# Two transformer layers in fp32 on one core: head preparation in ten slots, modulation tiles dealt anew, the output projection begun inside attention

### What does this kernel compute?

```python
def _layer(x, g_pre, g_post, w_in, a_qn, a_kn, b_qn, b_kvn, w_uq, w_ukv, rpb, w_out, row, col):
    h = _rms_norm(x, g_pre)
    proj = jnp.einsum('bsd,de->bse', h, w_in)
    (a_q, a_k, a_v, a_g, b_cq, b_ckv, b_kr, b_g,
     c_q, c_k, c_v, c_g) = jnp.split(proj, split_points, axis=-1)
    qa = _rope_axial(_rms_norm(a_q.reshape(B, S, A_HEADS, HEAD_DIM), a_qn), row, col)   # 8 heads of 128
    ka = _rope_axial(_rms_norm(a_k.reshape(B, S, A_KV_HEADS, HEAD_DIM), a_kn), row, col) # 2 heads
    o_a = _dense_block_attention(qa, ka, va).reshape(B, S, A_HEADS * HEAD_DIM) * jax.nn.silu(a_g)
    cq = _rms_norm(b_cq, b_qn)              # latents: queries 512 wide, keys and values 256 wide
    qb = jnp.einsum('bsr,re->bse', cq, w_uq)
    ckv = _rms_norm(b_ckv, b_kvn)
    kv = jnp.einsum('bsr,re->bse', ckv, w_ukv)
    ...
    o_b = _dense_block_attention(q_full, k_full, vb).reshape(B, S, B_HEADS * B_V) * jax.nn.silu(b_g)
    o_c = _neighbourhood_attention(qc, kc, vc, rpb).reshape(B, S, C_HEADS * HEAD_DIM) * jax.nn.silu(c_g)
    y = jnp.einsum('bse,ed->bsd', jnp.concatenate([o_a, o_b, o_c], axis=-1), w_out)
    return x + _rms_norm(y, g_post)

# second_block, from the condition c alone:
mod = (jax.nn.silu(c) @ w_ada[l] + b_ada[l]).reshape(B, 6, 1, D)
```

### What does the change do?

The head preparation, which took slots 1 to 8 of the 24 feature-major units, takes slots 1 to 10, cut into smaller pieces. Four modulation tiles of a layer move from the feature-major projection into the last two groups of the token-major one, and the rest is dealt out over slots 11 to 23, two at a time in three of them. The first unit of the output projection has its low half and its first operand quarter made in attention rounds 2 and 3; TensorE runs 8 of its 24 matmuls in round 6 and 5 in round 7. ScalarE makes the high halves of the first two units at other points of the rounds. The latents' results `qnT`, `qpT` and `vB` move to other, free memory.

```diff
@@ -77,7 +77,7 @@
...
-ADA_TM, ADA_FM, ADA_ATT, ADA_WO = 20, 20, 2, 16
+ADA_TM, ADA_FM, ADA_ATT, ADA_WO = 24, 16, 2, 16
 ADA_LAYER = ADA_TM + ADA_FM + ADA_ATT + ADA_WO
...
@@ -94,6 +94,7 @@
...
 PLACE = (3, 2, 0, 1)
+EARLY = (8, 13)
 TM_END = B_KR + 64 - (TM_G - 1) * 512
...
@@ -147,7 +148,7 @@
 FM_SLOTS = FM_G * R
-FM_MODS = [()] * 8 + [(a,) for a in range(8)] + [(8 + 2 * a, 9 + 2 * a) for a in range(4)] + [(16 + a,) for a in range(4)]
+FM_MODS = [()] * 11 + [(a,) for a in range(4)] + [(4, 5), (6,), (7, 8), (9,), (10, 11)] + [(12 + a,) for a in range(4)]
 assert len(FM_MODS) == FM_SLOTS and sum(map(len, FM_MODS)) == ADA_FM
@@ -263,12 +264,12 @@
...
         cqT, ckvT = area(WH + 2560, 4, SEQ), area(WH + 3584, 2, SEQ)
-        qnT, qpT = area(WL, 4, SEQ), area(WL + 1024, 4, SEQ)
+        qnT, qpT, vB = PT[:, :, 512:1024], PT[:, :, B_CQ:B_CQ + 512], PT[:, :, 0:512]
+        qn_heads, qp_heads = [q.rearrange("p t (h q) -> p t h q", h=2) for q in (qnT, qpT)]
         knT, kpT = area(WL + 2048, 4, SEQ), area(WL + 3072, SEQ)
...
         nbias = area(HH + 4096, 4, T, SEQ)
-        vB = area(HH + 6144, T, 512)
         qpe, qpe2 = area(HH + 7168, T, 4, 64), area(HH + 7680, T, 4, 64)
...
@@ -474,25 +475,28 @@
...
-            def rows_group(g, n, pair, cols=512, use=None, layer=None, after_first=None, place=(0, 1, 2, 3)):
-                pe.wait_ge(tm_free, n + 1)
+            def rows_slice(g, s, pair, cols, place, first, end):
+                for n in range(first, end):
+                    t, kk, j = n // 12, n // 3 % 4, n % 3
+                    tok, w, k = slice(t * P, (t + 1) * P), slice(kk * 512, kk * 512 + cols), 4 * place[s] + kk
+                    lhs, rhs = ((hh, wh), (hh, wl), (hl, wh))[j]
+                    last = mm(ps[:, 2 * pair + t, 0:cols], lhs[:, k, tok], rhs[:, s % 2, w], start=s == 0 and kk == 0 and j == 0,
+                              stop=s == R - 1 and kk == 3 and j == 2, skip_group_check=True)
+                return last
+            def rows_group(g, n, pair, cols=512, use=None, layer=None, after_first=None, place=(0, 1, 2, 3), begun=0):
+                if not begun:
+                    pe.wait_ge(tm_free, n + 1)
                 for s in range(R):
-                    if use is not None:
-                        operand_part(use, s)
-                    if layer is not None:
-                        norm_part(layer, s)
-                    split(g, s)
-                    for t in range(T):
-                        tok = slice(t * P, (t + 1) * P)
-                        for kk in range(4):
-                            w, k = slice(kk * 512, kk * 512 + cols), 4 * place[s] + kk
-                            first, end = s == 0 and kk == 0, s == R - 1 and kk == 3
-                            o = ps[:, 2 * pair + t, 0:cols]
-                            mm(o, hh[:, k, tok], wh[:, s % 2, w], start=first, stop=False)
-                            mm(o, hh[:, k, tok], wl[:, s % 2, w], start=False, stop=False)
-                            last = mm(o, hl[:, k, tok], wh[:, s % 2, w], start=False, stop=end)
-                    last.then_inc(unit_done, 1)
+                    if s or not begun:
+                        if use is not None:
+                            operand_part(use, s)
+                        if layer is not None:
+                            norm_part(layer, s)
+                        split(g, s)
+                    rows_slice(g, s, pair, cols, place, 0 if s else begun, 24).then_inc(unit_done, 1)
                     if after_first is not None and s == 0:
...
@@ -567,8 +571,8 @@
...
                             elif i == 2:
-                                mm(o, qnT[:, h, q], knT[:, h, :], start=True, stop=False)
-                                last = mm(o, qpT[0:64, h, q], kpT[0:64, :], start=False, stop=True)
+                                mm(o, qn_heads[:, h // 2, h % 2, q], knT[:, h, :], start=True, stop=False)
+                                last = mm(o, qp_heads[0:64, h // 2, h % 2, q], kpT[0:64, :], start=False, stop=True)
                             else:
...
@@ -624,6 +628,7 @@
...
+                gw = l * LAYER_G + (TM_G + FM_G + LAT_G)
                 for j in range(ROUNDS):
...
@@ -633,6 +638,13 @@
...
                     last.then_inc(t_full, 1)
+                    if j == ROUNDS - 2:
+                        pe.wait_ge(tm_free, l * TM_N + (TM_G + 1))
+                        operand_part(l, 0)
+                        split(gw, 0)
+                        rows_slice(gw, 0, 0, 512, PLACE, 0, EARLY[0])
+                    elif j == ROUNDS - 1:
+                        rows_slice(gw, 0, 0, 512, PLACE, EARLY[0], EARLY[1])
                     if j < ROUNDS - 2:
...
@@ -655,8 +667,7 @@
...
                 for i in range(WO_G):
-                    rows_group(l * LAYER_G + (TM_G + FM_G + LAT_G + i), l * TM_N + (TM_G + i), i % 2, use=None if i else l,
-                               place=PLACE)
+                    rows_group(gw + i, l * TM_N + (TM_G + i), i % 2, use=None if i else l, place=PLACE, begun=0 if i else EARLY[1])
                 keep_awake(40, 7)
@@ -1099,18 +1110,20 @@
...
                 for j in range(ROUNDS):
+                    if j == 2:
+                        high(gw0, 0).then_inc(hi_done, 1)
                     if j < ROUNDS - 2:
...
                         f(probT[j % 2], ps[:, 4:6, :], ACT.Copy).then_inc(pt_done, 1)
+                        if j == 2:
+                            act.wait_ge(o_done, ROUNDS * l + 2)
+                            act.sem_inc(act_passed, 1)
+                            high_heads(0)
+                        elif j == 3:
+                            next_high(gw0, 0)
                         exps(j + 2)
-                    if j == 2:
-                        high(gw0, 0).then_inc(hi_done, 1)
-                    elif j == 3:
-                        next_high(gw0, 0)
-                act.wait_ge(pv_full, ROUNDS * l + 6)
                 act.wait_ge(o_done, ROUNDS * l + 4)
                 act.sem_inc(act_passed, 1)
-                high_heads(0)
                 high_heads(1)
...
@@ -1606,18 +1619,20 @@
...
-            def rotate(dst, src, tmp, cos, sin, heads, half):
+            def swapped(src, tmp, sin, heads, half):
...
                     return a.rearrange("p h (a s n) -> p h a s n", a=2, s=2)
-                n = cos.shape[-1]
-                c3 = cos[:, None, :].to_broadcast([P, heads, n])
                 s5 = sin.rearrange("p (a s n) -> p a s n", a=2, s=2)
...
                 st.done()
-                st(tt(dst, src, c3, ALU.mult))
+            def rotate(dst, src, tmp, cos, sin, heads, half):
+                swapped(src, tmp, sin, heads, half)
+                st(tt(dst, src, cos[:, None, :].to_broadcast([P, heads, cos.shape[-1]]), ALU.mult))
                 st.done()
...
@@ -1658,17 +1673,20 @@
...
                     next_low(l * LAYER_G + (TM_G - 2 + j // R), j % R, TM_END if R - 1 <= j < 2 * R - 1 else 512)
-                    if j < R:
-                        modulation(l_ada + (TM_G // 2 - 1) * R, j)
-                def squares_of(t):
+                    modulation(l_ada + (TM_G // 2 - 1) * R, j)
+                def head_squares(t):
                     sq = (rot1, rot2)[t]
...
                     st(tt(sq, qk, qk, ALU.mult))
-                    cq, ckv = PT[:, t, B_CQ:B_CQ + 512], PT[:, t, B_CKV:B_CKV + 256]
+                    cq = PT[:, t, B_CQ:B_CQ + 512]
                     st(stt(junk[t], cq, 1.0, cq, ALU.mult, ALU.mult, accum_out=ssq[:, 20 + t:21 + t]))
...
+                def sums_of(t):
+                    sq = (rot1, rot2)[t]
+                    ckv = PT[:, t, B_CKV:B_CKV + 256]
                     st(stt(junk[t][:, 0:256], ckv, 1.0, ckv, ALU.mult, ALU.mult, accum_out=ssq[:, 22 + t:23 + t]))
...
@@ -1685,17 +1703,25 @@
...
-                def gains(t):
-                    qk = PT[:, t, 0:QK_HEADS * HD].rearrange("p (h d) -> p h d", d=HD)
-                    st(tt(rot1, qk, rsq[:, 10 * t:10 * t + 10].unsqueeze(2).to_broadcast([P, QK_HEADS, HD]), ALU.mult))
+                def heads_of(t):
+                    return PT[:, t, 0:QK_HEADS * HD].rearrange("p (h d) -> p h d", d=HD)
+                def scaled(t):
+                    st(tt(rot1, heads_of(t), rsq[:, 10 * t:10 * t + 10].unsqueeze(2).to_broadcast([P, QK_HEADS, HD]), ALU.mult))
                     st.done()
+                def gains():
                     st(tt(rot1[:, 0:8], rot1[:, 0:8], g_qk[:, l, 0, :].unsqueeze(1).to_broadcast([P, 8, HD]), ALU.mult))
...
+                def swap(t):
+                    swapped(rot1, rot2, c1("sin", T, HD)[:, t, :], QK_HEADS, 32)
                 def turn(t):
-                    qk = PT[:, t, 0:QK_HEADS * HD].rearrange("p (h d) -> p h d", d=HD)
-                    rotate(qk, rot1, rot2, c1("cos", T, HD)[:, t, :], c1("sin", T, HD)[:, t, :], QK_HEADS, 32).then_inc(qk_ready, 1)
```

(39 more changed lines are left out.)

### What did one profiled run look like?

How to read it: one execution, slowest core, us unless ns; L and a number is a source line. 1 busy time by engine, 2 the same in 40 slices (tenths; PEclk the granted TensorE clock), 3 DMA queues, 4 the chain that set the end, 5 groups by cost and what they waited for, 6 DMA issues and landing times.

```text
span 3057.9 us, 43944 instructions
## 1 busy us (share of the span) xinstructions
PE 2937.6 (96%) x16000; PEld 2487.5 (81%) x16000; DVE 2136.1 (70%) x2797; ACT 1306.8 (43%) x1638; POOL 332.3 (11%) x322
## 2 busy tenths in 40 slices
PE   6999999999999999999999999999999999999997
PEld 5888778888787888887888788888888888877786
DVE  5576666587666667687469688546885478888745
ACT  4343444343444334364445444444444444444343
POOL 0011001011001000120059700000000000000001
PEclk9999999999999999799999999999999999999999
DMA  7858276757376777337444555555545555445453
GB/s 281 283 212 293 113 278 216 279 211 270 137 276 236 251 289 284 142 112 247 174 156 167 178 179 178 180 193 190 179 172 185 192 181 177 178 176 176 171 192 137
DMA packets 99455, 620.59 MB, mean 203 GB/s; under 512 B 11024, under 2 KB 11152, under 8 KB 36752
## 3 DMA queue, kind: packets, MB, share of 16 engines
q1 hardware_dynamic: 70400, 509.88, 47.0%
q0 software_dynamic: 28944, 109.26, 10.0%
HBM read 616.99 MB, written 2.10 MB: 202 GB/s over the span
## 4 chain that ended last, share of the span: by engine, by line
PE 82%; DVE 7%; issue 3%; ACT 3%; POOL 2%; DMA 2%; DVEq 0%; POOLq 0%; SPq 0%; ACTq 0%
PE ps L513 24%; PE ps L863 17%; PE ps L515 12%; PE ps L492 6%; PE ps L494 6%; PE ps L493 6%; PE ps L903 6%; POOL wl L1513 2%; DVE wl L1580 2%; DMA aring<-in_ada 1%; ACT BIG L964 1%; ACT wh L964 1%; PE ps L830 1%; PE ps L654 1%; PE ps L708 1%
## 5 line engine op out<-in xcount | busy, mean ns | idle before, releaser
L964 ACT ACTIVATE wh<-ring 128x2048 fp32r<-128x2048 f32 (+1 forms) x499 | 897.1, 1804 | 1379.1 <-PE ps L515 725.8
L1580 DVE TENSOR_TENSOR wl<-ring,wh 128x2048 fp32r<-128x2048 f32 (+1 forms) x434 | 988.4, 2277 | 669.1 <-ACT wh L964 395.8
L513 PE MATMUL ps<-hhl,wh 128*128 128x512 f32 x3712 | 1320.0, 399 | 28.7 <-DVE wl L1580 15.2
L515 PE MATMUL ps<-hhl,wl 128*128 128x256 f32 x3712 | 1041.1, 280 | 0.0
L513 PEld LDWEIGHTS ps<-hhl,wh 128*128 128x128 f32 x3712 | 698.6, 188 | 195.8 <-DVE wl L1580 17.7
L515 PEld LDWEIGHTS ps<-hhl,wl 128*128 128x128 f32 x3712 | 703.4, 189 | 0.1
L492 PE MATMUL ps<-wh,hhl 128*128 128x512 f32 (+1 forms) x864 | 335.0, 388 | 7.2 <-DVE wl L1580 5.4
L494 PE MATMUL ps<-wh,hhl 128*128 128x512 f32 (+1 forms) x864 | 331.9, 384 | 0.0
L493 PE MATMUL ps<-wl,hhl 128*128 128x512 f32 (+1 forms) x864 | 331.8, 384 | 0.0
L1596 DVE SCALAR_TENSOR_TENSOR aring<-aring,BIG 128x1024 f32<-128x1024 f32 x192 | 233.7, 1220 | 25.6 <-DMA aring<-in_ada 23.9
L863 PE MATMUL ps<-wh,stage_h 128*128 128x512 f32 x760 | 203.5, 390 | 4.1 <-issue 1.9
(11 more groups left out here) (261 smaller groups left out, 2599.7 us busy)
## 6 DMA issues: line engine op xcount, KB each, us to landing
ring<-in_stream SPq DMA_DIRECT2D x480, 1024.0 KB, 4.8
aring<-in_ada POOLq DMA_DIRECT2D x192, 512.0 KB, 5.0
X<-in_x SPq DMA_DIRECT2D x1, 2048.0 KB, 11.8
BIG<-in_nbr_bias POOLq DMA_DIRECT2D x2, 1024.0 KB, 5.6
BIG<-in_g_post POOLq DMA_DIRECT2D x2, 1024.0 KB, 5.2
out<-X SPq DMA_DIRECT2D x4, 512.0 KB, 3.8
BIG<-in_decays POOLq DMA_DIRECT2D x2, 768.0 KB, 5.6
BIG<-in_cond SPq DMA_DIRECT2D x1, 1024.0 KB, 13.8
```

The lines of the kernel that those rows point to most:

```text
L513: mm(ps[:, 4 + c, :], wh[:, c % 2, w], hhl[:, k, :, :].rearrange("p a b -> p (a b)"), start=(k == 0), stop=False, skip_group_check=True)
L515: last = mm(ps[:, 4 + c, 0:SEQ], wl[:, c % 2, w], hh[:, k, :], start=False, stop=(k == KD - 1), skip_group_check=True)
L964: return nc.scalar.activation(o, i, func, **kw)
L1580: return tt(blocks(wl[:, c % 2, :], cols), blocks(ring[:, c, :], cols), blocks(wh[:, c % 2, :].bitcast(F32), cols), ALU.subtract)
```

### How fast was the old version?

| | |
|---|---|
| time, median of 3 runs (lowest to highest) | 3060.03 us (3059.24 to 3063.43) |
| the profiled execution: its time, its span | 3059.6 us, 3057.9 us |
| TensorE (PE) busy | 2937.6 us, 96% |
| VectorE (DVE) busy | 2136.1 us, 70% |
| ScalarE (ACT) busy | 1306.8 us, 43% |
| GpSimd (POOL) busy | 332.3 us, 11% |
| mean granted clock of TensorE | 0.987 of full speed |
| HBM traffic over the span | 202 GB/s |

### What was predicted before the run?

TensorE was taken to set the pace in the layers, halted where a VectorE slot outlasts its unit; 2 x (5 + 0.8 - 0.7 + 1) = 12 us, 3060 to 3048 us, range 3040 to 3056.

### Did it help?

About level: a run takes 0.33% less time than it did.

The changed kernel took 3051.66 us (median; 3043.56 to 3065.23), the kernel before 3061.01 us (3055.53 to 3073.72) in the same series, a ratio of 0.9967 with a 95% interval of 0.9957 to 0.9977: about 10 us, or 0.33%, faster. The profiled executions have spans of 3047.2 us and 3057.9 us, 10.7 us apart.

The account below looks back on a forecast made before the run.

Parts of the forecast that it names:

- The main cause: Feature-major projection, both layers: VectorE slots with gains and turn, 7.29 us against a unit of about 5.7, make TensorE wait.
- 5 us of waits: Feature-major projection: ten slots take back 5 us per layer of TensorE's 6.3 and 7.4 us waits on low halves.
- 0.8 us of clock: Feature-major projection: about 0.8 us per layer won from TensorE's granted clock, 0.93 before the change.
- the dealing of the tiles: Feature-major projection: dealing modulation tiles singly removes part of waits for paired transfers, 1.5 us at the end, within the 5.
- Tiles in the short units: Units of 320 columns, 3.5 us each: four more modulation tiles there arrive late and cost 0.7 us per layer.
- The early matmuls: Last attention rounds: thirteen matmuls end the output projection's first unit 3 us earlier; mostly longer wait at third, 1 us kept.
- one weight transfer fewer: Output projection, beside the first modulation tile's transfer: the expected source of the 1 us won per layer.

### Why was the prediction right, and where it was not?

I predicted 3048 us, 12 us faster, from the profile; 10 us were measured. That the sum came so close is luck: in the profiled executions the feature-major stages gave 16.1 us where I had put 11.6 us, and the attention and output stages took 2.5 us more where I had put 2 us less, so that two errors of 4.5 us cancelled.

**The main cause holds.** The gain is made in the feature-major stage of the two layers, where VectorE's slots had held TensorE. With the head preparation in ten slots and the tiles dealt anew, and nothing else changed, the kernel took 3047.79 us against 3063.11 us in its series, a ratio of 0.9954 (0.9939 to 0.9969). In the profiled executions the stage went from 144.9 us in either layer to 137.7 and 135.9 us with the full change. TensorE's waits for low halves there went from 6.3 and 7.4 us to 2.1 and 3.3 us, all of it at the stage's entry or just behind it.

**The gain of this stage was mis-sized.** I took back 5 us of waits and 0.8 us of clock a layer; the stage gave 7.1 and 9.0 us. Of these 5.0 and 6.6 us were idle time of TensorE (6.47 and 7.55 us before, 1.51 and 0.93 us after), and 2.2 and 2.4 us were its busy time (138.38 and 137.35 us before, 136.21 and 135.00 us after), at the same matmuls. So the clock is the term that was furthest off, and in the second layer the waits too. The busy times scatter from one execution to the next (133.4 to 138.0 us over ten such stages of five kernels, with a mean of 135.1 us), the idle times hardly (0.9 to 2.2 us, with a mean of 1.1 us). The stretch from 196 to 222 us of the first layer had a granted clock of 0.93 before and 1.00 after, where TensorE was busy without a break.

**The cause was named too narrowly.** I put nearly all of it to the slots of VectorE that hold the gains and the turn, 7.29 us long, and gave the dealing of the tiles only part of 1.5 us. The longest wait stood behind another slot: the second turn with a modulation tile behind it, 8.55 us from low halves to low halves, which cost TensorE 2.72 and 2.73 us in the two layers. I also took it that the tiles would be dealt singly, while three pairs remain. With the old slots put back and the new dealing kept, that slot had no tile and took 7.27 us, the wait behind it 1.35 us, and the stages took 138.7 and 138.8 us, still 6 us less than before; ten stages with both parts had a mean of 136.5 us. TensorE's idle time in a stage was 7.0 us before (mean of the layers), 3.9 us with the new dealing alone, 6.2 us with the new slots and twenty tiles behind them, and 1.1 us with both parts. With the new slots kept and the tiles counted as before (twenty of them in the thirteen slots left) VectorE waited 21.4 us for tiles in the first layer alone (6.1 us before), and the kernel took 3063.26 us, ratio 1.0005 (0.9994 to 1.0015). The two parts need each other: head preparation over ten slots leaves thirteen for the tiles, and these carry sixteen tiles but not twenty. How much each would bring with the other at its best stays open. The two undoings sum to more than the gain. In the return to twenty tiles a pair of tiles stands in the last slot and holds the next stage by 3.7 us. By its time the return to the old slots lost everything (3061.01 us, ratio 0.9999, 0.9981 to 1.0017) while in its trace the two layers are 5.2 us shorter than before, of 11.4 us with the full change, and the second block, which is the same code, took 8.7 us more than before.

**Tiles in the short units: right in kind.** For late transfers of the tiles that moved into the units of 320 columns I took 0.7 us off a layer; the stretch to the first feature-major unit grew by 0.6 and 1.6 us.

**The early matmuls: the step that failed.** I saw that the third unit of the output projection waits for low halves behind a modulation tile, that the tile is issued after the last attention round, and that most of the 3 us won ahead of it would turn into a longer wait; and then I gave 1 us a layer to one weight transfer fewer beside the tile. That 1 us is not there. In the first layer the tile took 7.1 us from issue to use before (373.83 to 380.92) and 7.1 us after (367.12 to 374.20), and the third unit starts 82.2 us behind the feature-major stage in both. In the second layer the tile was issued 71.7 us behind the feature-major stage in place of 73.3 us, but took 6.9 us to its use in place of 5.6 us, so the third unit starts after 82.0 us in place of 82.4 us. Over all kernels in which VectorE waits for this tile it took 6.8 to 7.1 us in seven of eight layers with the early matmuls and 5.6 to 6.1 us in five of six without them; why is not shown.

I also left out the clock. TensorE's wait grew from 1.97 to 4.79 us in the first layer and from 0.49 to 4.62 us in the second. In the first, two stretches of 8 us around it had a granted clock of 0.69 and 0.89 (0.85 and 0.93 before the change); in the second, the stage grew by 2.2 us, all of it behind the start of the third unit. With the thirteen matmuls taken out, and all else kept, the wait was 1.05 us in the first layer, the clock there 1.00, and the attention and output stages of the two layers took 333.8 us in place of 339.0 us. Of these 5.2 us, 4.7 lie behind the start of the third unit (91.9 - 89.7 in the first layer, 82.9 - 80.3 in the second), where both kernels run the same matmuls. So in the profiled executions the early matmuls do not merely win nothing: they cost 5.2 us against the same kernel without them. Against the kernel before, which lost clock in its first layer too, the stages are only 2.5 us longer. The times do not settle it (3049.86 us without them, ratio 0.9954, 0.9930 to 0.9978, against 0.9967, 0.9957 to 0.9977, with them).

The Trainium skill, in "TensorE: Matmul & The Clock Gate", Part 1, says that the clock's level follows how busy TensorE has been of late, with 1.2 and 2.4 GHz as the two levels. In these terms a granted clock of 1.00 is 2.4 GHz throughout, and 0.69 or 0.89 is a stretch with part of it at 1.2 GHz. The traces agree that it falls around idle time: all three kernels with a wait of 4.5 us or more at this place in the second layer took 164.9 us or more for the stage, the three with a wait near 0.5 us (the kernel before is one) took 162.7, 162.7 and 162.8 us. Whether one long wait costs more than the same idle time in several short ones, no run here shows.

**The tile holds the third unit, shown by moving it.** With the first tile of the output projection taken behind the low half of the third unit, and all else as in the full change, TensorE did not wait ahead of that unit, the kernel took 3041.17 us, ratio 0.9937 (0.9915 to 0.9958), and the attention stages 326.3 us in place of 339.0 us. In that order the trace has the thirteen matmuls worth something: without them the same stages took 330.0 us and the kernel 3045.71 us, ratio 0.9944 (0.9924 to 0.9965). The intervals overlap, so the times alone do not show it.

### What carries over to other kernels?

Before work is moved ahead of a wait, ask what opens the wait. If it is a transfer that is issued by an event that does not move, the work moved ahead comes back as a longer idle stretch, and TensorE's clock may fall in it. An engine that takes transfers in program order between pieces of work for others should take them behind the piece that is needed first. And a slot schedule has two budgets, the engine's time a slot and the transfers a slot; a change that frees one by filling the other, as ten slots in place of eight do, has to be paid in both. Where two whole executions differ by a few us, look first at a part of the program that did not change, and at the idle time of the engine that sets the pace.

### What was not expected of the hardware?

The granted clock added to the effect of a wait. Around one wait of 4.79 us the clock was 0.69 and 0.89 over 16 us, and the first matmul of the unit took 0.80 us in place of 0.50 us. Around a wait of 1.97 us at the same place it was 0.85 and 0.93, and the first matmul took 0.50 us. Around a wait of 1.05 us the clock was 1.00. In the feature-major stage before, the clock was 0.93 over 26 us in which TensorE was idle only 3.3 us, in waits of 2.7 us at most.

The second block, the same code in all eight kernels, took 2143.4 to 2154.9 us in their profiled executions. TensorE's busy time in it went from 2083.1 to 2095.4 us over the same number of matmuls, at a mean granted clock of 0.99 and 0.98.
